# Two-half norms of a transformer trunk: the order of the second half's post-norm and the first half's pre-norm

## The diff under test

Each engine's program in the tail is put in another order. VectorE, after the first half's post-norm, takes the second half out of PSUM, forms the first half's pre-norm variance and the second half's post-norm variance one behind the other, and scales and adds the second half; only then does it make the first three chunks of the first half's h, then the second half's pre-norm variance, then the other five chunks, then the second half's eight. ScalarE takes two logarithms before two exponentials, and squares the second half's x before it casts the first half's heads. TensorE sums all the second half's x squares ahead of the next product's heads. GpSimd makes all four weight splits before the rests of h. Where the norm lies between the layers, the next product's four blocks are issued in two parts of four chunks.

```diff
--- before.py
+++ after.py
@@ -1846,14 +1846,12 @@
 
     dve.tensor_scalar(core.rstd[:, pre, COLS[h]], core.ps[:, 2 * pre + h, 0:HALF], 1.0 / D, EPS, ALU.mult, ALU.add
                       ).then_inc(y.var, 1)
-    dve.wait_ge(y.inverse, y.nth(pre, h))
 
 
 def y_vector_post(core, y, dve, h):
 
     xT, yT = core.xT, core.yT
-    dve.wait_ge(y.summed, h + 1)
-    variance(core, y, dve, 0, h)
+    dve.wait_ge(y.inverse, y.nth(0, h))
 
     def add(k):
         dve.wait_ge(y.scaled, KD * h + k + 1)
@@ -1867,17 +1865,37 @@
     add(KD - 1)
 
 
-def y_vector_pre(core, y, dve, h):
-
-    dve.wait_ge(y.sq_used, KD * (h + 1))
-    variance(core, y, dve, 1, h)
-    for k in range(KD):
+def y_vector_pre(core, y, dve, h, k0, k1):
+
+    dve.wait_ge(y.inverse, y.nth(1, h))
+    for k in range(k0, k1):
         if k >= 4:
             dve.wait_ge(y.h_hi, KD * h + k - 3)
             dve.wait_ge(y.h_lo, KD * h + k - 3)
         dve.scalar_tensor_tensor(core.h[:, k % 4, COLS[h]], core.xT[:, k, COLS[h]],
                                  core.gains[:, k, y.pre:y.pre + 1], core.rstd[:, 1, COLS[h]], ALU.mult, ALU.mult
                                  ).then_inc(y.h32, 1)
+
+
+def y_vector_tail(core, y, dve):
+
+    y_vector_take(core, y, dve, 0)
+    dve.wait_ge(y.summed, 1)
+    variance(core, y, dve, 0, 0)
+    y_vector_post(core, y, dve, 0)
+    y_vector_take(core, y, dve, 1)
+    if y.pre is not None:
+        dve.wait_ge(y.sq_used, KD)
+        variance(core, y, dve, 1, 0)
+    dve.wait_ge(y.summed, 2)
+    variance(core, y, dve, 0, 1)
+    y_vector_post(core, y, dve, 1)
+    if y.pre is not None:
+        y_vector_pre(core, y, dve, 0, 0, 3)
+        dve.wait_ge(y.sq_used, 2 * KD)
+        variance(core, y, dve, 1, 1)
+        y_vector_pre(core, y, dve, 0, 3, KD)
+        y_vector_pre(core, y, dve, 1, 0, KD)
 
 
 def y_scalar_body(core, y, act, i):
@@ -1898,16 +1916,18 @@
                    ).then_inc(y.tail_squared, 1)
 
 
-def inverse_root(core, y, act, pre, h):
-
-    n = y.nth(pre, h)
+def log_variance(core, y, act, pre, h):
+
     r = core.rstd[:, pre, COLS[h]]
-    act.wait_ge(y.var, n)
+    act.wait_ge(y.var, y.nth(pre, h))
     act.activation(r, r, ACT.Ln).then_inc(y.log, 1)
-    act.wait_ge(y.log, n)
+
+
+def root_from_log(core, y, act, pre, h):
+
+    r = core.rstd[:, pre, COLS[h]]
+    act.wait_ge(y.log, y.nth(pre, h))
     act.activation(r, r, ACT.Exp, scale=-0.5).then_inc(y.inverse, 1)
-    if n < y.nth(1 if y.pre is not None else 0, 1):
-        act.preload_act_table(ACT.Ln)
 
 
 def x_square(core, y, act, h, k):
@@ -1929,7 +1949,9 @@
     act.preload_act_table(ACT.Ln)
     for j in range(y.per):
         tail_square(core, y, act, 0, j)
-    inverse_root(core, y, act, 0, 0)
+    log_variance(core, y, act, 0, 0)
+    root_from_log(core, y, act, 0, 0)
+    act.preload_act_table(ACT.Ln)
     cast(0)
     if y.pre is not None:
         for k in range(4):
@@ -1937,21 +1959,26 @@
         cast(1)
         for k in range(4, KD):
             x_square(core, y, act, 0, k)
-        if not y.ahead:
-            cast(2)
-        inverse_root(core, y, act, 1, 0)
-        for k in range(KD):
-            h_head(core, y, act, 0, k)
+        cast(2)
     for j in range(y.per):
         tail_square(core, y, act, 1, j)
-    if y.ahead:
-        cast(2)
-    cast(3)
-    inverse_root(core, y, act, 0, 1)
     if y.pre is not None:
+        log_variance(core, y, act, 1, 0)
+    log_variance(core, y, act, 0, 1)
+    if y.pre is not None:
+        root_from_log(core, y, act, 1, 0)
+    root_from_log(core, y, act, 0, 1)
+    if y.pre is not None:
+        act.preload_act_table(ACT.Ln)
+        cast(3)
         for k in range(KD):
             x_square(core, y, act, 1, k)
-        inverse_root(core, y, act, 1, 1)
+        for k in range(3):
+            h_head(core, y, act, 0, k)
+        log_variance(core, y, act, 1, 1)
+        root_from_log(core, y, act, 1, 1)
+        for k in range(3, KD):
+            h_head(core, y, act, 0, k)
         for k in range(KD):
             h_head(core, y, act, 1, k)
 
@@ -1965,29 +1992,21 @@
 def y_pool_tail(core, y, pool):
 
     i = y.bodies - 1
-    for k in range(2 if y.ahead else 3):
+    for k in range(4):
         cast_lo(core, pool, y.seg, i, k, y.first)
     if y.pre is not None:
-        for k in range(4):
+        for k in range(KD):
             h_rest(core, y, pool, 0, k)
-    if not y.ahead:
-        cast_lo(core, pool, y.seg, i, 3, y.first)
-    if y.pre is not None:
-        for k in range(4, KD):
-            h_rest(core, y, pool, 0, k)
-        if y.ahead:
-            cast_lo(core, pool, y.seg, i, 2, y.first)
-            cast_lo(core, pool, y.seg, i, 3, y.first)
         for k in range(KD):
             h_rest(core, y, pool, 1, k)
 
 
-def query_head(core, y, pe, n):
+def query_head(core, y, pe, n, part):
 
     weights_ready(core, pe, core.starts[4] + n)
     w_hi, w_lo = block_hi(core, n, P), block_lo(core, n, P)
     out = core.ps[:, 4 + n, 0:HALF]
-    for a in range(KD):
+    for a in range(4 * part, 4 * part + 4):
         if n == 0:
             pe.wait_ge(y.h_hi, a + 1)
             pe.wait_ge(y.h_lo, a + 1)
@@ -2066,10 +2085,10 @@
                             pe.wait_ge(y1.h_lo, KD * h + a + 1)
                         last = pe.matmul(out, w_hi[:, a, :], core.hlo[:, a, COLS[h]], start=False, stop=(a == KD - 1))
                     return last
+                for k in range(KD):
+                    pre_sum(core, y1, pe, 1, k)
                 for k in range(4):
                     heads(k, 0)
-                    pre_sum(core, y1, pe, 1, 2 * k)
-                    pre_sum(core, y1, pe, 1, 2 * k + 1)
                 for k in range(4):
                     rests(k, 0)
                 for k in range(4):
@@ -2131,10 +2150,10 @@
                     pe.wait_ge(k_moved, n_turn)
                 y_tensor_tail(core, y2, pe, freed_2)
                 if y2.pre is not None:
-                    for k in range(4):
-                        query_head(core, y2, pe, k)
-                        pre_sum(core, y2, pe, 1, 2 * k)
-                        pre_sum(core, y2, pe, 1, 2 * k + 1)
+                    for k in range(KD):
+                        pre_sum(core, y2, pe, 1, k)
+                    for n in range(8):
+                        query_head(core, y2, pe, n // 2, n % 2)
 
             @block.scalar
             def _(act):
@@ -2176,12 +2195,7 @@
                 dve.memset(gate[:, :, 0:2], 0.0).then_inc(cleared, 1)
                 dve.wait_ge(ssq_clear, 1)
                 y_vector_body(core, y1, dve, 0)
-                y_vector_take(core, y1, dve, 0)
-                y_vector_post(core, y1, dve, 0)
-                y_vector_pre(core, y1, dve, 0)
-                y_vector_take(core, y1, dve, 1)
-                y_vector_post(core, y1, dve, 1)
-                y_vector_pre(core, y1, dve, 1)
+                y_vector_tail(core, y1, dve)
 
                 def body(i):
                     for q in range(2):
@@ -2214,14 +2228,7 @@
                     dve.tensor_copy(rows[:, 512 * j:512 * j + w], ps[0:18, 4 + j % 4, 0:w]).then_inc(k_moved, 1)
                 for i in range(1, y2.bodies - 1):
                     y_vector_body(core, y2, dve, i)
-                y_vector_take(core, y2, dve, 0)
-                y_vector_post(core, y2, dve, 0)
-                if y2.pre is not None:
-                    y_vector_pre(core, y2, dve, 0)
-                y_vector_take(core, y2, dve, 1)
-                y_vector_post(core, y2, dve, 1)
-                if y2.pre is not None:
-                    y_vector_pre(core, y2, dve, 1)
+                y_vector_tail(core, y2, dve)
 
             @block.gpsimd
             def _(pool):
```

## The computation

```python
def _rmsnorm(x, g):
    xf = x.astype(jnp.float32)
    y = xf * lax.rsqrt(jnp.mean(xf * xf, -1, keepdims=True) + NORM_EPS)
    return (y * g.astype(jnp.float32)).astype(x.dtype)
...
        x = x + _rmsnorm(out, g[1])
        h = _rmsnorm(x, g[2])
        out, fb = _conv_ffn(h, ffn_w_up[i], ffn_conv_w[i], ffn_conv_b[i], ffn_w_down[i],
                            state_ffn_conv[i] if sample else None)
        ffn_bufs.append(fb)
        x = x + _rmsnorm(out, g[3])
```

## The kernel as it stood

| | before |
|---|---|
| median of 3 runs | 1796.99 us (1796.43 to 1798.74) |
| the profiled execution | 1797.45 us |
| its span in the profile | 1795.8 us |
| mean granted TensorE clock | 0.941 |
| TensorE matmuls busy | 1586.3 us (88%) |
| VectorE busy | 777.7 us (43%) |
| ScalarE busy | 631.0 us (35%) |
| GpSimd busy | 597.2 us (33%) |

### Its profile

How to read it: one execution, slowest core, us unless ns; L and a number is a source line. 1 busy time by engine, 2 the same in 40 slices (tenths; PEclk the granted TensorE clock), 3 DMA queues, 4 the chain that set the end, 5 groups by cost and what they waited for, 6 DMA issues and landing times. The chain is left out here.

```text
span 1795.8 us, 33797 instructions
## 1 busy us (share of the span) xinstructions
PE 1586.3 (88%) x13100; PEld 1277.8 (71%) x13100; DVE 777.7 (43%) x1343; ACT 631.0 (35%) x1115; POOL 597.2 (33%) x458
## 2 busy tenths in 40 slices
PE   5989967887979868999999977999786999999996
PEld 4668855665756656888887855877664688888785
DVE  2634146555454454544442242344345554443224
ACT  4432222332223353333331243435425433333122
POOL 3033201111101335655552333323233565555330
PEclk9899967988989889999999988999988999999998
DMA  9523047111212411333342212334221233334211
GB/s 214 148 71 95 24 126 256 49 48 48 70 39 68 130 47 48 106 93 93 98 130 81 79 41 61 118 98 131 67 71 47 59 105 94 93 102 119 76 36 50
DMA packets 227440, 158.56 MB, mean 88 GB/s; under 512 B 12810, under 2 KB 221354, under 8 KB 227010
## 3 DMA queue, kind: packets, MB, share of 16 engines
q1 hardware_dynamic: 225484, 151.48, 29.2%
q0 software_dynamic: 1856, 5.70, 1.5%
HBM read 146.46 MB, written 19.02 MB: 92 GB/s over the span
## 5 line engine op out<-in xcount | busy, mean ns | idle before, releaser
L282 POOL TENSOR_TENSOR wlo<-wst,whi 128x1024 bf16<-128x1024 f32 (+1 forms) x180 | 416.5, 2317 | 510.6 <-ACT whi L271 510.5
L298 PE MATMUL ps<-hhi,whi 128*128 128x272 f16 x1760 | 493.6, 280 | 36.7 <-PEq L184 31.7
L299 PE MATMUL ps<-hlo,whi 128*128 128x272 bf16 x1760 | 493.6, 280 | 0.0
L300 PE MATMUL ps<-hhi,wlo 128*128 128x272 f16 x1760 | 493.3, 280 | 0.0
L271 ACT CAST whi<-wst 128x1024 f16<-128x1024 f32 (+1 forms) x180 | 197.1, 1103 | 201.2 <-PE ps L300 190.6
L298 PEld LDWEIGHTS ps<-hhi,whi 128*128 128x128 f16 x1760 | 173.0, 98 | 72.9 <-issue 39.3
L298 PE MATMUL ps<-g_hi,whi 128*128 128x272 f16 x704 | 197.6, 281 | 0.0
L299 PEld LDWEIGHTS ps<-hlo,whi 128*128 128x128 f16 x1760 | 173.0, 98 | 34.3
L299 PE MATMUL ps<-g_lo,whi 128*128 128x272 bf16 x704 | 197.4, 280 | 0.0
L300 PE MATMUL ps<-g_hi,wlo 128*128 128x272 f16 x704 | 197.3, 280 | 0.0
L300 PEld LDWEIGHTS ps<-hhi,wlo 128*128 128x128 bf16 x1760 | 173.1, 98 | 32.7
(11 more groups left out here) (409 smaller groups left out, 2604.9 us busy)
## 6 DMA issues: line engine op xcount, KB each, us to landing
wst<-in_ffn_w_up SPq DMA_DIRECT2D x88, 512.0 KB, 3.9
wst<-in_ffn_w_down SPq DMA_DIRECT2D x32, 704.0 KB, 4.8
wst<-in_gla_w_in SPq DMA_DIRECT2D x24, 512.0 KB, 3.8
wst<-in_nsa_w_in SPq DMA_DIRECT2D x20, 512.0 KB, 3.8
out_win_s<-in_state_win_kv SPq DMA_DIRECT2D x8, 1016.0 KB, 16.9
chunks<-in_cache_nsa_kv SPq DMA_DIRECT2D x16, 256.0 KB, 25.6
chunks<-in_cache_nsa_kv POOLq DMA_DIRECT2D x16, 256.0 KB, 21.9
wst<-in_cache_nsa_kv SPq DMA_DIRECT2D x32, 128.0 KB, 2.4
```

Of the source, the lines that this page charges most:

```text
L282: pool.tensor_tensor(core.wlo[:, k, 0:w], core.wst[:, k, 0:w], core.whi[:, k, 0:w], ALU.subtract).then_inc(core.w_lo, 1)
L298: pe.matmul(out, a_hi, b_hi, start=start and j == 0, stop=False)
L299: pe.matmul(out, a_hi, b_lo, start=False, stop=False)
L300: last = pe.matmul(out, a_lo, b_hi, start=False, stop=stop and j == n - 1)
```

## On the chip

Faster: a run takes 1.1% less time than it did.

After the change the kernel took 1779.30 us (median of 4 runs, 1776.81 to 1780.38) against 1797.87 us before (4 runs, the three of the page before and one more, 1796.43 to 1801.66): 18.6 us less, a ratio of 0.9893 with a 95% interval of 0.9879 to 0.9907. The profiled execution took 1779.42 us, its span is 1777.7 us and the mean granted TensorE clock 0.942 (0.941 before).

A forecast was written before the change was run, and what follows sets the result against it. The prediction took a serial chain through VectorE, ScalarE and TensorE in three norms as the bound, not TensorE's work. Gains of 6 + 6 + 9.5 = 21.5 us, less about 1 us for the clock, gave about 1776 us, range 1764 to 1787.

The forecast's parts named there:

- TensorE stands for 10 us because ScalarE squares the second half only after the first half's pre-norm: Three norms' tails: TensorE waits about 10 us each before the post-norm sums, since ScalarE squares the second half late.
- The chain after the squares: First up-projection norm: sums, roots, scaling and adding follow early squares; last root ready near 668.5 us, last chunk near 670.7.
- The add beside a GpSimd weight split: Second half's adds: a weight split now falls into them, adding about 2 us; one add had taken 2.37 instead of 0.50.
- About 6 us in each of the two up-projection norms: Second half's first block of heads done near 681.8 us instead of 687.8, a gain of about 6 us per norm.
- The sum: Whole kernel: gains of 6, 6 and 9.5 us, less about 1 us for the clock, giving about 1776 us.
- 1 us for a clock that falls: Whole kernel: TensorE's clock falls in the new gaps, taking about 1 us off the gain.
- Between the layers about 9.5 of the 11.3 us of TensorE's wait go: Norm between the layers: the next stage waits for the last chunk; about 9.5 of TensorE's 11.3 us wait disappear.
- What is lost is cover: Up-projection norms: first half's heads no longer run during the second half's post-norm; three blocks and rests, about 9.4 us, follow.
- The way to the other side, heads at half clock and adds held up for 10 us a norm: Uncovered heads at half clock and splits delaying adds cost some 10 us a norm, 1805 us; slower by over 0.2%: 0.05.

## Looking back

### Why the prediction was right, and what it missed

The time forecast was 1776 us with a range of 1764 to 1787, and 1779.3 was measured: 18.6 us faster, a ratio of 0.9893 (0.9879 to 0.9907).

**The main cause.** A tail is the end of an output product, where its result goes through the norms in two halves of the tokens. Before, in the three tails that have a pre-norm, the second half stood behind the first half's work at two places of queues that run in program order. On VectorE its copies out of PSUM and on ScalarE its squares stood behind the first half's pre-norm (they started at 657.82 and 658.28 us in the first tail), so TensorE idled about 10 us in each tail. On TensorE the sums of its x squares stood between blocks of the next product's heads, so VectorE waited 5.4, 8.1 and 7.0 us for the last variance. The change frees both places at once. With TensorE's sums alone moved ahead the kernel took 1791.8 us (ratio to before 0.9955), with the copies and squares alone moved ahead 1795.96 us (0.9986), with both 1780.51 us (0.9901), and with the whole change 1779.3 us (0.9893). By the traces, from the first tail to the last, the two steps win 4.8 and 3.4 us alone and 18.0 us together, as much as the change's 17.7. The Trainium skill, "PSUM — Partial Sum Buffer", section "Engine vs sequencer instructions", says that ScalarE's and VectorE's queues are strictly first in, first out and that matmuls start in program order; these traces agree: with the squares early, TensorE waited 5.27 us at a sum while heads with their data ready stood behind it.

**"TensorE stands for 10 us because ScalarE squares the second half only after the first half's pre-norm": right, but a part of the cause.** The wait fell from 31.6 to 4.1 us over the kernel. The squares were not late by ScalarE alone, since VectorE's copies, which they read, started only 0.46 us ahead of them. And with that wait taken away alone the kernel won 2.8 us: TensorE then waited at the sums, and VectorE 7.64 us for the last variance. The prediction counted the other part, the sums moved ahead, only as heads that lose their cover.

**The chain after the squares: nearly right.** The prediction added up squares, sums, two roots and the adds to a last root at 668.5 us; it was ready at 669.6 (669.20 and 0.43). The first half's last chunk was put at 670.7 and was cast at 672.1. The terms as they are written add up to 667.7 and not 668.5: the last square and its sum are not among them, and took 1.3 us (665.66 to 666.99). The squares, put at 2 us, kept TensorE 1.2 us. The sums of squares, put at 2.5 us, took 4.0 us (650.54 to 654.55), with slow matmuls, 2.97 us for a group that took 2.00 us in the first half; the granted clock was 0.63 from 650.5 to 654.6 us. The add beside a GpSimd weight split took 2.37 us again, as supposed (the split ran from 660.05 for 2.61 us).

**"About 6 us in each of the two up-projection norms": the mis-sized term.** The prediction let the heads' last three blocks and the rests, 9.4 us, follow the first half's last chunk, so that the second half would start near 680 us. From the first variance of one tail to that of the next these two norms gave 4.0 and 4.1 us. The second half's heads began at 682.6 us: 1.4 us of that is the chain above, and about 1 us is the heads and rests behind the last chunk, 10.4 us (672.1 to 682.6) instead of 9.4, with matmuls spaced 0.22 us from 670.6 to 674 where they are otherwise 0.12 us apart. In the other direction, the kernel before had such slow matmuls too, from 688.1 to about 691 us, after its chunks came one by one, and these are fast after the change. From the first variance to the first copy of the up-projection's result the tail got 4.72 us shorter (60.80 to 56.08), of which 0.8 us was lost again before the next tail.

**The sum: part of that miss was made good elsewhere.** The terms were 6, 6 and 9.5 us less 1 us for a clock that falls, so 20.5 us. The two up-projections fell 3.9 us short. But the 1 us for the clock did not come: over 65 us from the first variance of each tail the granted clock was 0.89, 0.84 and 0.87 before, and 0.89, 0.92 and 0.89 after. And 0.8 us of the gain lie outside the stretches between the first and the last tail, where the prediction had nothing. That the forecast came so near is in that part luck.

**"Between the layers about 9.5 of the 11.3 us of TensorE's wait go": right.** The wait at the end of that stage fell from 11.32 to 1.08 us, and tail to tail 9.7 us were won.

**"What is lost is cover": right, but not forced by the gain.** The heads of the first half no longer run under the second half's post-norm. With the squares early and the sums behind all heads, which keeps the cover, the stretches from an up-projection's tail to the next tail were 5.7 and 2.1 us shorter than with the sums ahead. But the stretch between the layers was 7.7 us longer, and the time was the same, 1781.3 us (0.9905 of before).

**The way to the other side, heads at half clock and adds held up for 10 us a norm:** both showed, but small, about 1 us for heads and rests and 2 us for one add, and the prediction's sum held the second already.

**The place of the scaling and adding, which names the change, is not its cause.** With it put back behind the first half's pre-norm, and only copies, squares and sums moved, the time was the same (1780.5 us). With it kept, but without the three chunks of the first half's h that are made and cast while the last root is taken, the kernel took 1789.9 us (0.9948 of before): TensorE then waited 3.14 us for the first chunk and began the heads 35.0 us after the tail's first variance; with the change it begins on three chunks at 31.7 us. The last variance was no earlier for that. The chunks over the root pay for what the new place of the scaling costs.

### What to carry to other kernels

When two halves of a job share engines whose queues run in program order, look for every place in a queue where the second half's next link stands behind work of the first half, and free all of them together: here one freed alone gave 2.8 us, the other 6.9, and both 18.2, since the wait moves to the queue that is still blocked. Read it from who waits on whom: a wait that vanishes at one line and comes back at another of the same engine, with the last link of the chain as late as before, is this case. Pieces of independent work are well put into the wait for a root, where three chunks were worth about 10 us over three norms here, and badly in turn with links of the chain that can't run yet: heads and sums in turn took 1796.0 us, all heads and then all sums 1781.3.

### What the runs showed of the hardware that was not expected

The granted TensorE clock over a stretch of 10 us was 0.50, its lower level of 1.2 GHz, with the second half's copies and squares alone moved ahead, where TensorE was busy for 5.75 us of it and had waited 5.27 us in one piece; in the same stretch, with the sums put behind all heads as well, it was busy for 8.86 us, at 1.00, which is 2.4 GHz. Two sums of squares took 1.27 us in the one and 0.62 us in the other. So an order of the same work with more waits in it also makes the work itself slower.

Two logarithms taken before two exponentials save little here: an exponential behind a logarithm starts 1.31 us after the logarithm's end (655.49 to 656.80), with a table load of 1.28 us between, and ScalarE had idled 4.34 us before the second logarithm, time enough for the first root alone (a load of 1.28 us and an exponential of 0.43). That was read from the trace after and not tried. The Trainium skill, "ScalarE: Activation LUTs", section "What ACT_TABLE_LOAD costs", gives about 1283 ns for the load, and the trace agrees (1.28 us); it adds 1380 ns of drain for every switch, and here the trace differs: the 1.31 us between the two leave no room for it.
